# Keeping the reciprocal standard deviations of two RMSNorms, and one square root for four rows of tiles in the last norm

### What does this kernel compute?

```python
def rms_norm(x, g):
    xf = x.astype(jnp.float32)
    y = xf * lax.rsqrt(jnp.mean(xf * xf, axis=-1, keepdims=True) + RMS_EPS)
    return (y * g.astype(jnp.float32)).astype(x.dtype)

def modulate(x, g, shift, scale):
    return rms_norm(x, g) * (1 + scale) + shift
...
h_lat = modulate(x, norm1_g[l], sh1, sc1)
z_f, z_x, z_y, z_g = split_in(h_lat @ w_in[l])
hf, hb = lru_scans(z_x, *lru_p, h0_lat)
x = x + g1 * merge_mixers(z_f, z_y, z_g, hf + hb, w_fourier[l], w_lru_out[l], w_o[l])
x = x + g2 * conv_ffn(modulate(x, norm2_g[l], sh2, sc2), rows,
                      ffn_w_up[l], ffn_conv_w[l], ffn_conv_b[l], ffn_w_down[l])
...
return rms_norm(x, final_g)
```

### Which lines change?

- In stage A the square root and the reciprocal of each tile are written to a column of a tile RSTD1 of 32 columns. Stage B reads them there, and does only the scaling of a step on DVE.
- In stage B, ACT squares each tile of the sum before it is stored and accumulates into a column of RSTD2. After the last tile one square root and one reciprocal work on all 32 columns. Stage G reads them there.
- In the final norm, the four squares come first, then one square root and one reciprocal over four columns, then the four products.
- RSTD1 and RSTD2 share the place of a small tile that isn't used after the setup.

```diff
--- before.py
+++ after.py
@@ -326,6 +326,8 @@
     GX = P.sb("GX", [128, 2048], BF16)
     SEL = P.sb("SEL", [2, 128], F32)
     EPS_AP = P.sb("EPS_AP", [128, 1], F32)
+    RSTD1 = P.sb("RSTD1", [128, 32], F32, off=P.offs["SEL"])
+    RSTD2 = P.sb("RSTD2", [128, 32], F32, off=P.offs["SEL"] + 128)
     ONE_AP = P.sb("ONE_AP", [128, 1], F32)
     DYN = (P.sb_off + 63) // 64 * 64
     ZX_OFF = DYN
@@ -341,6 +343,8 @@
 
     cb = {k: Buf(k) for k in ["ident", "cc", "modc", "modp", "lrup", "lrup2", "H0", "fcp", "rows", "gates", "sel", "fgt", "eps"]}
     smallb = [Buf(f"small{i}") for i in range(32)]
+    r1b = [Buf(f"r1_{i}") for i in range(32)]
+    r2b = [Buf(f"r2_{i}") for i in range(32)]
     zxb = [[Buf(f"zx{m}_{b}") for b in range(8)] for m in range(8)]
     zfb = [Buf(f"zf{n}") for n in range(32)]
     yb = [[Buf(f"y{g}_{b}") for b in range(8)] for g in range(4)]
@@ -426,16 +430,20 @@
 
     nstate = {"i": 0}
 
-    def norm_stats(xt, xbuf, XS, xsb, JUNK, jb):
+    def norm_stats(xt, xbuf, XS, xsb, JUNK, jb, rstd=None, rbuf=None, save=None, sbuf=None):
         i = nstate["i"]
         nstate["i"] += 1
+        xs, xb_ = XS[i % len(XS)], xsb[i % len(XS)]
+        if rstd is not None:
+            P.op("dve", TS(xs[:], xt, rstd, None, ALU.mult), reads=[xbuf, rbuf], writes=[xb_])
+            return (xs, xb_)
         sc = small[:, (2 * i) % 64:(2 * i) % 64 + 2]
         smb = smallb[i % 32]
-        xs, xb_ = XS[i % len(XS)], xsb[i % len(XS)]
+        dst, dbuf = (save, sbuf) if save is not None else (sc[:, 1:2], smb)
         P.op("act", ACT(JUNK[:], xt, AF.Square, accum_out=sc[:, 0:1]), reads=[xbuf], writes=[jb, smb])
-        P.op("act", ACT(sc[:, 1:2], sc[:, 0:1], AF.Sqrt, bias=EPS_AP[:, 0:1], scale=1.0 / D), reads=[smb, cb["eps"]], writes=[smb])
-        P.op("dve", RECIP(sc[:, 1:2], sc[:, 1:2]), reads=[smb], writes=[smb])
-        P.op("dve", TS(xs[:], xt, sc[:, 1:2], None, ALU.mult), reads=[xbuf, smb], writes=[xb_])
+        P.op("act", ACT(dst, sc[:, 0:1], AF.Sqrt, bias=EPS_AP[:, 0:1], scale=1.0 / D), reads=[smb, cb["eps"]], writes=[dbuf])
+        P.op("dve", RECIP(dst, dst), reads=[dbuf], writes=[dbuf])
+        P.op("dve", TS(xs[:], xt, dst, None, ALU.mult), reads=[xbuf, dbuf], writes=[xb_])
         return (xs, xb_)
 
     def norm_finish(hdl, Scol, Bcol, out_fn, obuf, tr_banks):
@@ -582,7 +590,7 @@
         def st(j):
             if j == 0:
                 P.dma("sp", XA[s_][:], x_v[blk], f"c_xa{s_}", writes=xab[s_])
-            return norm_stats(XA[s_][:, j, :], xab[s_][j], XS, xsb, JUNK, jb)
+            return norm_stats(XA[s_][:, j, :], xab[s_][j], XS, xsb, JUNK, jb, save=RSTD1[:, blk * 4 + j:blk * 4 + j + 1], sbuf=r1b[blk * 4 + j])
 
         def fin(j, hdl):
             norm_finish(hdl, S1[:, 0, :], B1[:, 0, :], lambda kc, j=j: HL[s_][:, kc, j * 128:(j + 1) * 128], hlb[s_][j], (0, 1))
@@ -837,7 +845,7 @@
         def st(j):
             q = blk * 4 + j
             xt_, xb__ = xq_load(q)
-            return norm_stats(xt_[:], xb__, XSB, xsbb, JUNKB, jbb)
+            return norm_stats(xt_[:], xb__, XSB, xsbb, JUNKB, jbb, rstd=RSTD1[:, q:q + 1], rbuf=r1b[q])
 
         def fin(j, hdl):
             norm_finish(hdl, S1[:, 0, :], B1[:, 0, :], lambda kc, j=j: HLB[blk % 2][:, kc, j * 128:(j + 1) * 128], hlbb[blk % 2][j], (0, 1))
@@ -907,7 +915,10 @@
                 ei += 1
                 P.op("dve", TT(tt[:], ps[bank][:], G1ROW[:, hc * 512:(hc + 1) * 512], ALU.mult), reads=[psb[bank], cb["rows"]], writes=[ttb])
                 P.op("dve", TT(xr[:, hc * 512:(hc + 1) * 512], xr[:, hc * 512:(hc + 1) * 512], tt[:], ALU.add), reads=[ttb, xrbf], writes=[xrbf])
+            P.op("act", ACT(JUNKB[:], xr[:], AF.Square, accum_out=RSTD2[:, q:q + 1]), reads=[xrbf], writes=[jbb, r2b[q]])
             P.dma("sp", x1_q[q], xr[:], "c_x1st", reads=[xrbf], writes=[x1b[q]])
+    P.op("act", ACT(RSTD2[:], RSTD2[:], AF.Sqrt, bias=EPS_AP[:, 0:1], scale=1.0 / D), reads=r2b + [cb["eps"]], writes=r2b)
+    P.op("dve", RECIP(RSTD2[:], RSTD2[:]), reads=r2b, writes=r2b)
     P.barrier()
 
     go = DYN
@@ -966,7 +977,7 @@
             if j < ja or j >= jb_:
                 P.op("pool", MS(H2W[s_][:, :, j * 128:(j + 1) * 128], 0.0), writes=[h2wb[s_][j]])
                 return None
-            return norm_stats(X1W[s_][:, j, :], x1wb[s_][j], XSG, xsgb, JUNKG, jgb)
+            return norm_stats(X1W[s_][:, j, :], x1wb[s_][j], XSG, xsgb, JUNKG, jgb, rstd=RSTD2[:, q0 + j:q0 + j + 1], rbuf=r2b[q0 + j])
 
         def fin(j, hdl):
             if hdl is not None:
@@ -1035,16 +1046,21 @@
                 xsl = X1W[s][:, q + 1, hc * 512:(hc + 1) * 512]
                 P.op("dve", TT(tt[:], ps[4 * hc + q][:], G2ROW[:, hc * 512:(hc + 1) * 512], ALU.mult), reads=[psb[4 * hc + q], cb["rows"]], writes=[ttb])
                 P.op("dve", TT(xsl, xsl, tt[:], ALU.add), reads=[ttb, x1wb[s][q + 1]], writes=[x1wb[s][q + 1]])
+        i = nstate["i"]
+        nstate["i"] += 4
+        c0_ = (2 * i) % 64
+        if c0_ + 8 > 64:
+            c0_ = 0
+        smb = smallb[(i % 32)]
+        scq = small[:, c0_:c0_ + 4]
         for q in range(4):
-            i = nstate["i"]
-            nstate["i"] += 1
-            sc = small[:, (2 * i) % 64:(2 * i) % 64 + 2]
-            smb = smallb[i % 32]
             xt = X1W[s][:, q + 1, :]
-            P.op("act", ACT(JUNKG[:], xt, AF.Square, accum_out=sc[:, 0:1]), reads=[x1wb[s][q + 1]], writes=[jgb, smb])
-            P.op("act", ACT(sc[:, 1:2], sc[:, 0:1], AF.Sqrt, bias=EPS_AP[:, 0:1], scale=1.0 / D), reads=[smb, cb["eps"]], writes=[smb])
-            P.op("dve", RECIP(sc[:, 1:2], sc[:, 1:2]), reads=[smb], writes=[smb])
-            P.op("dve", STT(OUTT[:, q, :], xt, sc[:, 1:2], FGROW[:], ALU.mult, ALU.mult), reads=[x1wb[s][q + 1], smb, cb["rows"]], writes=[otb[q]])
+            P.op("act", ACT(JUNKG[:], xt, AF.Square, accum_out=scq[:, q:q + 1]), reads=[x1wb[s][q + 1]], writes=[jgb, smb])
+        P.op("act", ACT(scq, scq, AF.Sqrt, bias=EPS_AP[:, 0:1], scale=1.0 / D), reads=[smb, cb["eps"]], writes=[smb])
+        P.op("dve", RECIP(scq, scq), reads=[smb], writes=[smb])
+        for q in range(4):
+            xt = X1W[s][:, q + 1, :]
+            P.op("dve", STT(OUTT[:, q, :], xt, scq[:, q:q + 1], FGROW[:], ALU.mult, ALU.mult), reads=[x1wb[s][q + 1], smb, cb["rows"]], writes=[otb[q]])
         out_tks.append(P.dma("sp", out_v[blk], OUTT[:], "c_out", reads=otb))
     finals = [out_tks[-1]]
     if debug:
```

### Where does the old version spend its time?

One profiled execution on the slowest core, in us unless ns is written; L12 is line 12 of the kernel. 1 busy time (PEld: TensorE's weight loads), 2 busy tenths in 40 slices (PEclk: granted clock), 3 DMA queues, 4 the chain that ended last, 5 costly groups with the idle time before them and its releaser, 6 DMA issues.

```text
span 4512.1 us, 51204 instructions; the slowest of 8 cores (4461.4 to 4512.1 us)
## 1 busy us (share of the span) xinstructions
PE 3359.9 (74%) x16992; PEld 1733.1 (38%) x16992; DVE 1494.9 (33%) x2255; ACT 1522.8 (34%) x2489; POOL 826.8 (18%) x296
## 2 busy tenths in 40 slices
PE   3127678863333398888958989889798897989998
PEld 1114444420110144444434545445454454545454
DVE  0133310047777544444432222222222222222222
ACT  0233321157676534434323233131322313223111
POOL 1011000001001000000013323233232333424241
PEclk9558889975656599999979989989899898989999
DMA  9869723200000155455551231513315132151413
GB/s 141 106 100 144 107 75 121 103 1 0 0 0 0 55 193 191 169 210 198 181 176 52 95 135 52 177 47 125 109 55 179 45 134 94 57 173 56 156 61 111
DMA packets 170742, 472.06 MB, mean 105 GB/s; under 512 B 13683, under 2 KB 61171, under 8 KB 168436
## 3 DMA queue, kind: packets, MB, share of 16 engines
q1 hardware_dynamic: 112006, 423.17, 27.3%
q0 software_dynamic: 58480, 45.62, 8.8%
HBM read 480.80 MB, written 65.54 MB: 121 GB/s over the span
## 4 chain that ended last, share of the span: by engine, by line
PE 57%; ACT 12%; DVE 11%; issue 10%; DMA 6%; another core or an unknown queue 2%; DVEq 0%; SPq 0%; POOL 0%; ACTq 0%; POOLq 0%
PE ps L174 55%; DMA X1W<-x_s 3%; ACT L189 2%; PE ps L178 2%; DVE LI L199 2%; DVE LI L203 2%; ACT H2W L189 2%; ACT LR L189 1%; ACT HL L189 1%; DVE H2W L195 1%; DMA XQ<-x 1%; ACT JUNKG L189 1%; DVE LHB L215 1%; DMA win_s<-w_in 1%
## 5 line engine op out<-in xcount | busy, mean ns | idle before, releaser
L174 PE MATMUL ps<-UG,DG 128*128 128x504 bf16 (+1 forms) x3168 | 834.3, 425 | 217.0 <-DVE UG L207 215.9
L199 POOL TENSOR_TENSOR DG<-identb,fcw 128x2304 bf16<-128x2304 bf16 x176 | 711.5, 4043 | 1427.4 <-PE ps L174 1427.4
L174 PE MATMUL ps<-H2W,rgn 128*128 128x320 bf16 x5632 | 795.4, 299 | 3.6 <-DVE H2W L195 3.6
L174 PEld LDWEIGHTS ps<-H2W,rgn 128*128 128x128 bf16 x5632 | 551.6, 98 | 237.6 <-issue 3.9
L174 PEld LDWEIGHTS ps<-UG,DG 128*128 128x128 bf16 x3168 | 334.5, 107 | 668.8 <-issue 396.3
L189 ACT ACT_TABLE_LOAD x242 | 310.5, 1283 | 525.3 <-PE ps L174 427.6
L203 DVE SCALAR_TENSOR_TENSOR PB<-ps,fcb,GTG 128x512 bf16<-128x512 f32 x176 | 132.2, 751 | 755.3 <-PE ps L174 699.5
L174 PE MATMUL ps<-HLB,rb 128*128 128x512 bf16 x1536 | 353.1, 386 | 11.2 <-ACT GT L189 5.6
L174 PE MATMUL ps<-LUB,GA 128*128 128x512 bf16 x128 | 74.1, 579 | 361.6 <-ACT LR L189 361.6
L189 ACT ACTIVATE UG<-ps 128x320 bf16<-128x320 f32 x352 | 146.8, 433 | 470.5 <-PE ps L174 470.5
L174 PE MATMUL ps<-rgn,PB 128*128 128x512 bf16 x1408 | 305.2, 379 | 0.0
(11 more groups left out here) (129 smaller groups left out, 3395.5 us busy)
## 6 DMA issues: line engine op xcount, KB each, us to landing
rgn<-wu_s SPq DMA_DIRECT2D x176, 512.0 KB, 4.3
rgn<-wd_s SPq DMA_DIRECT2D x176, 512.0 KB, 4.2
rb<-win_s SPq DMA_DIRECT2D x96, 512.0 KB, 5.3
CSB<-cs SPq DMA_DIRECT2D x16, 2048.0 KB, 7.6
XQ<-x SPq DMA_DIRECT2D x64, 512.0 KB, 6.7
X1W<-x_s SPq DMA_DIRECT2D x6, 3072.0 KB, 18.4
XA<-x SPq DMA_DIRECT2D x8, 2048.0 KB, 17.6
rb<-wr_s SPq DMA_DIRECT2D x32, 512.0 KB, 4.0
```

The source lines that it names most:

```text
L174: return lambda e: e.matmul(out, lhsT=lhsT, rhs=rhs, start=start, stop=stop)
L199: return lambda e: e.tensor_tensor(out=out, in0=in0, in1=in1, op=op)
```

### How fast was the old version?

| | |
|---|---|
| timed runs, median (lowest to highest) | 4778.55 us (4706.53 to 4880.7) |
| the profiled execution's own time | 4513.61 us |
| its span, slowest core | 4512.1 us |
| spans of the eight cores | 4461.4 to 4512.1 us |
| PE busy | 3359.9 us (74%) |
| DVE busy | 1494.9 us (33%) |
| ACT busy | 1522.8 us (34%) |
| table loads on ACT | 242, 310.5 us |
| chain that ended last | PE 57%, ACT 12%, DVE 11%, issue 10%, DMA 6% |
| load of a window of six tiles in stage G | median 18.4 us from issue to landing |

### What was expected?

PE was taken to bound both stages, stopping at every norm step. The terms 196 + 56 + 24 - 22 - 8 = 246 us, from a start of 4778.55 us, gave 4530 us, range 4400 to 4640 us.

### Faster or slower?

Run time went down by 5.7%.

The changed kernel took 4258.04 us, the median of ten runs (4240.16 to 4727.43); the kernel before, timed with it in ten runs, took 4547.53 us (4504.85 to 4880.7). Compared over comparable runs the ratio is 0.9431, with a 95% interval of 0.9413 to 0.9449: 5.7% faster. In some executions of either kernel the cores of a die show a lower granted clock (0.76 to 0.83, where the others have 0.85 to 0.88) and take some 110 to 470 us longer; the three runs behind the 4778.55 us that the prediction started from lie among such times, the profiled execution of 4513.61 us does not.

A forecast was written before the change was run, and what follows sets the result against it.

The forecast's parts named there:

- The step that failed: the start of the sum: Whole kernel: the forecast started from 4778.55 us, the time before the change, and predicted 4530 us.
- The saved values in the feed-forward stage: Stage G: less PE idle time and full clock behind it save 5.6 us in each of 35 steps, 196 us.
- the first step of each block: Stage G: it waits for the load of its window and keeps the low clock, so no gain was counted.
- The saved values in the merge stage: Stage B: PE waits less for the scaled tile, about 2 us from each of 28 steps, 56 us.
- The norms in front of the first blocks: Two norms in front of each stage's first block, stages B and G: some 24 us gained.
- The batched final norm: Block ends of stage G: last product and the evictions PE waits for end about 2.7 us later, 22 us lost.
- The added squares in the merge stage: Stage B: they delay the next block's first eviction by about 1 us, 8 us lost in all.
- The rival that the prediction named: Whole kernel: a clock granted less once PE pauses less; the prediction text given states no size or chance for it.

### Why the gain was right and the predicted time wrong

**The main cause.** In each norm step between the matmuls of the feed-forward stage (stage G), a square, a table load, a root and a reciprocal stood on ACT and DVE ahead of the PSUM evictions (the copies out of PE's output memory) that PE waits for. Taking them out shortened PE's pause from 3.5 to 0.8 us and kept PE at its full clock behind it. With the saved values used in that stage alone the kernel took 0.9545 of the time before (0.9481 to 0.9608), and the stage took 201 us less (2178.2 to 1977.3 us, medians over the cores): 110 us of pauses in front of the convolution matmuls and 82 us of those matmuls' own time (over the six cores with complete records), and 9 us in front of the first block. It is the pause that counts, not the work: four added scalings on DVE in each step, with no work back on ACT, took 204 us of the stage's gain away again and left the kernel at 0.9918 (0.9884 to 0.9952), while the square put back on ACT alone cost 13 us of pauses, and that stage as a whole 3 us.

**The step that failed: the start of the sum.** The prediction took its gain of 246 us off 4778.55 us, the median of three runs, and treated the 265 us between them and the profiled execution as something that would stay. It did not: ten runs of the kernel before, these three among them, had a median of 4547.53 us, and six of the seven others lay between 4504.85 and 4578.16 us. The clocks of the three runs are not on record; other runs of the same kernel at 4621 to 4865 us all had the cores of a die at a lower granted clock (0.76 to 0.83). Had the 246 us been taken from the profiled execution, the forecast would have been 4513.61 - 246 = 4268 us, against the 4258.04 us measured. The range of 4400 to 4640 us was laid around the wrong start and so excluded the 4240.16 to 4259.39 us of seven of the ten runs of the changed kernel.

**That the gain came out so close is in part luck.** On the median core the spans fell by 229 us, less than the 246 forecast; the metric fell by some 257 us, mostly since the slowest core of the kernel before lay 33 us behind the median one and the slowest of the changed kernel only 7. And among the terms of the sum two errors cancelled, as follows.

**The saved values in the feed-forward stage** were put at 35 steps x 5.6 us = 196 us, and the first step of each block at nothing, because it waits for the load of its window anyway. Used there alone, and over six cores, they took 168 us off the later steps of the blocks: 90 us of pauses (94 expected) and 78 us of the matmuls' own time (102 expected). The clock's part was oversized because one slow group on one core was read and every step taken to be like it. There were 34 such steps and not 35, as the last window has one tile fewer to norm; on the core that was read the matmuls behind all 34 were slow, but over six cores behind 186 of 204, and a slow group took 6.7 us on average and not 6.94. The first steps did gain: at six of the seven PE paused for 1.0 to 3.0 us where it had paused for 3.4 to 7.3, which makes 21 us, and the matmuls behind them took 10 us less; those at the block ends took 5 us more. So the 196 us came true by two errors that cancel.

**The saved values in the merge stage** (stage B) were put at 28 steps x 2 us = 56 us. Used there alone they shortened the stage by 68 us (772.8 to 704.6 us), 6 us of them in front of its first block (36.2 us from the first load to the first projection matmul before, 30.4 us after). PE's pauses before the transposes fell from 92.3 to 39.5 us. The step is right.

**The norms in front of the first blocks** were put at 24 us and gave some 15 us: 6 us in the merge stage and 10 us in the feed-forward stage (53.0 to 43.4 us from the first load of a window to the first up-projection). Why it was not 24 is not shown.

**The batched final norm** was put at 8 x 2.7 = 22 us of loss. Alone on the kernel before it cost 25 us in the timed runs and 29 us in the stage; on top of the saved values it cost 38 us (1977.3 to 2015.6 us). The direction is right, the size was too small. The part that was foreseen, the later end of the four products, lengthened the pause at each block's end from 7.9 to 10.3 us, or some 19 us for eight blocks. The other 21 us came at the first steps behind them (over six cores, 13 us of pauses and 8 us of matmuls that were at half clock more often, behind 28 of 36 such steps where it had been 6 of 36). PE and the load of the next window start later by the same amount, 1.8 us apart in both kernels; but the load took 18.4 us in the median where it took 16.8 us without the batching. Why it took longer, and whether the batching did that, stays open. The saved values gain and the batching costs. The Trainium skill, in "ScalarE: Activation LUTs", section "What ACT_TABLE_LOAD costs", puts a switch of tables at 1283 ns and a drain of about as much again. The trace agrees with the first: 1.28 us. It shows no drain: in the batched norm the square's sum is read by 2520.45 us, the load starts at 2520.52 us and the root at 2521.81 us. And the batching saved no table load (242 in the kernel before and with the batching alone): before, one load at 2613.64 us served all four roots of a final norm.

**The added squares in the merge stage** were put at 8 us. That stage took 708.6 us with them and 704.6 us without, and 781 us where they came without the saved values of that stage, 8 us more than before; both lie within the 10 us by which its length varies, so the term is not measured.

**The rival that the prediction named**, a clock that is granted less once PE pauses less, did not come true. The mean granted clock rose from 0.855 to 0.877 on the slowest cores.

### What carries over to other kernels?

Read a norm step, or any side work placed between matmuls, by what it puts ahead of the next eviction in each engine's queue: the square cost 0.4 us a step where it mostly hid behind DVE, and four cheap scalings on DVE cost as much as the whole root chain. Before batching small operations, ask who waits for the first of them: here three tiles that were ready waited for the last one, and PE behind them, and no table load was saved. And take the start of a forecast from an execution whose spans and clocks you can see on all cores, not from a median of a few runs for which you have neither.

### What did the runs show of the hardware that was not expected?

The clock behind a pause is not set by the pause's length alone. The 18 convolution matmuls behind a norm step took 225 ns each at full clock and more than 260 ns where the half clock reached them. Over the six cores of each profiled execution with complete records, counted at the later steps of the blocks:

| kernel | pause | groups slow |
|---|---|---|
| changed | 0.8 to 1.2 us | 0 of 204 |
| changed, square back on ACT | 1.2 to 1.6 us | 0 of 204 |
| changed, square and root back on ACT | 2.8 to 3.2 us | 34 of 204 |
| before | 3.4 to 3.8 us | 186 of 204 |
| changed, scaling five times on DVE | 4.2 to 4.6 us | 204 of 204 |

A group of the kernel before, core 7, from the timeline, that kept the full clock behind a pause for which others lost it:

```profile
2655.94 4.05 PE L174 MATMUL ps<-UG,DG 128*128 128x512 bf16 x18 [3.52 <-DVE UG L207]
```

The slow groups averaged 370 ns a matmul in the kernel before and 337 ns with the scaling five times, so a longer pause was not followed by a longer stretch at half clock. The Trainium skill, in "TensorE: Matmul & The Clock Gate", section "What's actually happening", says that the window over which the monitor of PE's clock looks is free-running and isn't reset when a kernel starts. That fits the same pause ending either way; no run here tests it.
